# Modulation weights of the prompt attention split into two fp32r parts

**Profile.** The page is one execution under the profiler, slowest core; times in us unless marked ns, Lnnn a source line. Parts: engine busy times, 40 slices in busy tenths (PEclk is TensorE's granted clock), DMA queues, the critical chain, the costliest instruction groups (busy, mean ns, idle before and its releaser), DMA issues. The chain is left out here.

```text
span 1789.0 us, 28600 instructions
## 1 busy us (share of the span) xinstructions
PE 1642.5 (92%) x11737; PEld 1452.2 (81%) x11737; DVE 775.8 (43%) x1391; ACT 537.5 (30%) x914; POOL 190.9 (11%) x185
## 2 busy tenths in 40 slices
PE   3999999999999998969789899889997999999996
PEld 2599999999999988758664454459997999999995
DVE  1145545546546432343343334344445544444224
ACT  3243433333433422100023223333333322232222
POOL 0003123223223220210000000000002000000000
PEclk9899999999999997878779899999998999999997
DMA  5431230330331316169333343345222224332321
GB/s 180 138 95 56 64 107 24 95 97 28 101 95 31 115 45 171 53 179 290 102 93 105 116 131 122 123 156 195 84 82 61 81 76 123 95 94 67 98 66 48
DMA packets 233001, 182.57 MB, mean 102 GB/s; under 512 B 8726, under 2 KB 225295, under 8 KB 232681
## 3 DMA queue, kind: packets, MB, share of 16 engines
q1 hardware_dynamic: 211434, 166.02, 30.7%
q10 hardware_dynamic: 21440, 14.77, 2.7%
HBM read 166.31 MB, written 23.02 MB: 106 GB/s over the span
## 5 line engine op out<-in xcount | busy, mean ns | idle before, releaser
L744 PE MATMUL dn_pg<-proj_xh,dn_wh 128*128 128x260 f32 x960 | 200.7, 290 | 6.6 <-DVE dn_wl L1055 6.2
L744 PE MATMUL dn_pg<-proj_xh,dn_wl 128*128 128x260 f32 x960 | 199.3, 289 | 0.0
L744 PE MATMUL dn_pg<-proj_xl,dn_wh 128*128 128x260 f32 x960 | 198.2, 288 | 0.0
L2427 PE MATMUL ff_ps<-ff_xh,mixers_ff_wh 128*128 128x266 f32 x704 | 146.0, 289 | 12.1 <-DVE ff_xl L2565 7.6
L744 PEld LDWEIGHTS dn_pg<-proj_xh,dn_wh 128*128 128x128 f32 x960 | 148.3, 190 | 8.2 <-DVE dn_wl L1055 7.5
L744 PEld LDWEIGHTS dn_pg<-proj_xh,dn_wl 128*128 128x128 f32 x960 | 148.4, 190 | 0.0
L744 PEld LDWEIGHTS dn_pg<-proj_xl,dn_wh 128*128 128x128 f32 x960 | 148.4, 190 | 0.0
L2427 PE MATMUL ff_ps<-ff_xh,mixers_ff_wl 128*128 128x266 f32 x704 | 145.4, 288 | 0.0
L2427 PE MATMUL ff_ps<-ff_xl,mixers_ff_wh 128*128 128x266 f32 x704 | 145.0, 288 | 0.0
L2427 PEld LDWEIGHTS ff_ps<-ff_xh,mixers_ff_wh 128*128 128x128 f32 x704 | 111.5, 191 | 13.2 <-DVE ff_xl L2565 8.1
L2427 PEld LDWEIGHTS ff_ps<-ff_xh,mixers_ff_wl 128*128 128x128 f32 x704 | 111.4, 191 | 0.0
(11 more groups left out here) (500 smaller groups left out, 3278.1 us busy)
## 6 DMA issues: line engine op xcount, KB each, us to landing
all_ring<-in_w_gu SPq DMA_DIRECT2D x44, 512.0 KB, 5.2
all_ring<-in_w_in SPq DMA_DIRECT2D x32, 512.0 KB, 6.5
att_ada<-in_w_ada SPq DMA_DIRECT2D x16, 1024.0 KB, 5.3
dn_xs<-in_w_in SPq DMA_DIRECT2D x24, 512.0 KB, 3.8
ff_deep<-in_w_down SPq DMA_DIRECT2D x7, 1408.0 KB, 6.6
fr_ada<-in_w_ada SPq DMA_DIRECT2D x8, 1024.0 KB, 8.7
all_ring<-in_cache_sel_kv SPq DMA_DIRECT2D x64, 128.0 KB, 2.2
all_ring<-in_cache_win_kv SPq DMA_DIRECT2D x16, 512.0 KB, 6.3
```

The source lines that it names most:

```text
L744: last = pe.matmul(pg[:, j, c, 0:HALF], w[:, j, k, :], x[:, k, c * HALF:(c + 1) * HALF], start=(k == 0 and term == 0), stop=(k == KD - 1 a ...
L2427: last = pe.matmul(ps[:, bank(u), c, 0:HX], w[:, j, k, :], x[:, k, c * HX:(c + 1) * HX], start=(k == 0 and w is wh and x is xh), stop=(k = ...
```

**Timings so far.**

| | us |
|---|---|
| time, median of three | 1793.72 (1791.76 to 1796.52) |
| span of the profiled execution | 1789.0 |
| TensorE busy in it | 1642.5 (92%) |
| DVE busy | 775.8 (43%) |
| ACT busy | 537.5 (30%) |
| attention steps, stretch 915 to 1195: TensorE busy | 255.11 of 280.00 |
| the same stretch: DVE busy | 111.41 |
| the same stretch: ACT busy | 91.23 |

**Reference program.**

```python
mod = jnp.einsum('bd,de->be', jax.nn.silu(c), P['w_ada']) + P['b_ada']
sh1, sc1, gt1, sh2, sc2, gt2 = [m[:, None, :] for m in jnp.split(mod, 6, axis=-1)]
...
o_b, win_new = _nsa(q_nsa, g_nsa, kv_nsa, q_pos, nsa_past, P['cmp_pe'], P['cmp_w1'], P['cmp_w2'], rel)
...
x = x + gt1 * _rms(mixed, P['norm_g'][1])
h = _rms(x, P['norm_g'][2]) * (1.0 + sc2) + sh2
gate, up = jnp.split(h @ P['w_gu'], 2, axis=-1)
x = x + gt2 * _rms((jax.nn.silu(gate) * up) @ P['w_down'], P['norm_g'][3])
```

**Patch.** The eight stationary blocks of `cT` (9 columns) become one fp32r operand `cTr` of 128 columns: 9 with the high part, 9 with the rest, the others zero. The weights of a slot are split by ACT (a copy to fp32r, four pieces of 128 x 512) and DVE (the difference, four pieces) into `ada_h` and `ada_ls`. TensorE multiplies `cTr` with both, 16 fp32r products a slot, into 128 rows of PSUM, of which 18 are kept; the transposition adds the two halves by a stacked identity `fold`. The next DMA waits for the last difference instead of the product. The split stands at the end of even steps, the products in odd steps, and the transposition in the even step after.

```diff
--- before.py
+++ after.py
@@ -1506,7 +1506,11 @@
     HALF_N = N // 2
     with Phase(nc, "att") as ph:
         ada = ph.sb("ada", [P, KD, 256])
-        rows = ph.sb("rows", [NMOD, 256])
+        ada_h = ph.at("ada_h", [P, KD, 256], st["kv_at"], F32R)
+        ada_ls = [ph.at(f"ada_l{n}", [P, KD // 2, 256], st["kv_at"] + m * T * 4, F32R) for n, m in enumerate((6, 10))]
+        cTr = ph.sb("cTr", [P, KD, P], F32R)
+        rows = ph.sb("rows", [2 * NMOD, 256])
+        fold = ph.sb("fold", [2 * NMOD, NMOD])
         lg = ph.sb("lg", [P, 2, 2, TP])
         PT = ph.sb("PT", [P, 2, NCH, TP])
         nm, sm, rc = (ph.sb(n, [P, 2, 2]) for n in ("nm", "sm", "rc"))
@@ -1537,7 +1541,7 @@
         pL = ph.ps("pL", [P, TP])
         pC = pX[:, 0:G * NCH * KV * NBLK].rearrange("p (g i k n) -> p g i k n", g=G, i=NCH, k=KV)
         pCT = pO[0:2 * NBLK, :]
-        pM = pX[0:NMOD, 0:256]
+        pM = pX[:, 0:256]
         pMT = pX[:, 256:256 + 2 * NMOD].rearrange("p (j n) -> p j n", n=NMOD)
         pV = pL[0:NR, 256:512]
         pg0, pq0, pb0 = pT[0:NR, 0, 0, 0:3 * H], pT[0:NR, 1, 0, :], pT[0:NR, 1, 1, :]
@@ -1552,6 +1556,8 @@
             "c_done", "c_logits", "c_max", "c_less", "c_exp", "c_sum", "c_ready", "c_turned", "c_kept", "vcm_ready")
         ada_in, ada_done, ada_kept, ada_turned, ada_added, modulated = sems(
             "ada_in", "ada_done", "ada_kept", "ada_turned", "ada_added", "modulated")
+        fold_in, c_zeroed, c_high, c_low, ada_high, ada_low = sems(
+            "fold_in", "c_zeroed", "c_high", "c_low", "ada_high", "ada_low")
         table_in, zeroed, q_ready, qm_ready, scalars_done, own_done, own_read, step, lq_max, lq_exp, lq_ready = sems(
             "table_in", "zeroed", "q_ready", "qm_ready", "scalars_done", "own_done", "own_read", "step", "lq_max", "lq_exp",
             "lq_ready")
@@ -1562,6 +1568,7 @@
         mod, par, cT = st["mod"], st["par"], st["cT"]
         FIRST, SLOTS = 2 * KD, 2 * KD
         SUB = NB * KV
+        PIECES = 4
         block = ph.block()
         keys = {0: 4, 1: 8}
 
@@ -1599,14 +1606,16 @@
 
             def load_modulation(slot):
                 if slot:
-                    sp.wait_ge(ada_done, slot + START)
+                    sp.wait_ge(ada_low, PIECES * slot + START)
                 load_ada(sp, io, ada[:], FIRST // 2 + slot, ada_in)
 
             sp.dma_start(table[:], io["page_table"].rearrange("b n -> (b n)").unsqueeze(0)).then_inc(table_in, 16)
             load_modulation(0)
+            for n in range(2):
+                sp.dma_start(fold[n * NMOD:(n + 1) * NMOD, :], io["consts"][0:NMOD, K_ID:K_ID + NMOD]).then_inc(fold_in, 16)
             sp.wait_ge(table_in, 16 + START)
             for n in range(-2, N):
-                if n >= 0 and n % 2 == 0 and n // 2 + 1 < SLOTS:
+                if n >= 0 and n % 2 == 1 and n // 2 + 1 < SLOTS:
                     load_modulation(n // 2 + 1)
                 if n + 2 < N:
                     for t in consumed_at(n + 2):
@@ -1619,6 +1628,7 @@
 
         @block.gpsimd
         def _(e):
+            e.memset(cTr[:].bitcast(F32), 0.0).then_inc(c_zeroed, 1)
             e.memset(qm[:], 0.0).then_inc(zeroed, 1)
             e.memset(PTm[:], 0.0).then_inc(zeroed, 1)
 
@@ -1653,20 +1663,23 @@
                 last.then_inc(c_turned, 1)
 
             def modulation(slot):
-                pe.wait_ge(ada_in, 16 * slot + 16 + START)
+                pe.wait_ge(ada_low, PIECES * (slot + 1) + START)
                 if slot:
                     pe.wait_ge(ada_added, slot + START)
                 else:
                     pe.wait_ge(c_logits, 2 + START)
+                    pe.wait_ge(c_low, 1 + START)
                 for k in range(KD):
-                    last = pe.matmul(pM, cT[:, k, :], ada[:, k, :], start=(k == 0), stop=(k == KD - 1))
+                    pe.matmul(pM, cTr[:, k, :], ada_h[:, k, :], start=(k == 0), stop=False)
+                    last = pe.matmul(pM, cTr[:, k, :], ada_ls[k // 4][:, k % 4, :], start=False, stop=(k == KD - 1))
                 last.then_inc(ada_done, 1)
 
             def turn_modulation(slot):
                 pe.wait_ge(ada_kept, slot + 1 + START)
+                if slot == 0:
+                    pe.wait_ge(fold_in, 32 + START)
                 for j in range(2):
-                    last = pe.matmul(pMT[:, j, :], rows[:, j * P:(j + 1) * P], consts[0:NMOD, K_ID:K_ID + NMOD],
-                                     start=True, stop=True)
+                    last = pe.matmul(pMT[:, j, :], rows[:, j * P:(j + 1) * P], fold[:], start=True, stop=True)
                 last.then_inc(ada_turned, 1)
 
             def values(m):
@@ -1754,10 +1767,10 @@
                     request_scores(br, 2 * q - 1)
                 if q == NB + 2:
                     request_turns(br)
-                if n % 2 == 0:
+                if n % 2:
                     modulation(n // 2)
-                else:
-                    turn_modulation(n // 2)
+                elif n:
+                    turn_modulation(n // 2 - 1)
                 if q < NB:
                     turn_keys(br, 2 * q + 1)
                     request_scores(br, 2 * q)
@@ -1767,6 +1780,7 @@
                 if n < G:
                     compressed(n)
             values(N // NCH - 1)
+            turn_modulation(SLOTS - 1)
             pe.wait_ge(r_out, 2 + START)
             pe.transpose(pK[:, 0:NR], acc[:], consts[0:NR, K_ID:K_ID + NR]).then_inc(out_turned, 1)
 
@@ -1796,7 +1810,14 @@
                 a.wait_ge(ada_done, slot + 1 + START)
                 if slot:
                     a.wait_ge(ada_turned, slot + START)
-                a.activation(rows[:], pM, ACT.Copy).then_inc(ada_kept, 1)
+                a.activation(rows[:], pM[0:2 * NMOD, :], ACT.Copy).then_inc(ada_kept, 1)
+
+            def split_modulation(slot):
+                a.wait_ge(ada_in, 16 * slot + 16 + START)
+                a.wait_ge(ada_done, slot + START)
+                for i in range(PIECES):
+                    part = slice(i * KD // PIECES, (i + 1) * KD // PIECES)
+                    a.activation(ada_h[:, part, :], ada[:, part, :], ACT.Copy).then_inc(ada_high, 1)
 
             def keep_keys(br, j):
                 J = SUB * br + j
@@ -1805,6 +1826,8 @@
                     a.wait_ge(l_done, J - 1 + START)
                 a.activation(KT[:, 1], pK[:], ACT.Copy).then_inc(kt_kept[1], 1)
 
+            a.wait_ge(c_zeroed, 1 + START)
+            a.activation(cTr[:, :, 0:NMOD], cT[:], ACT.Copy).then_inc(c_high, 1)
             a.wait_ge(lq_max, 1 + START)
             a.activation(lq[:], lq[:], ACT.Exp, bias=mx[:, 2:3], accum_out=sx[:, 2:3]).then_inc(lq_exp, 1)
             a.wait_ge(c_less, 1 + START)
@@ -1816,10 +1839,12 @@
                 if n + 1 < N:
                     exps(n + 1)
                     scale(n + 1)
-                if n % 2 == 0:
+                if n % 2:
                     keep_modulation(n // 2)
                 if q < NB:
                     keep_keys(br, 2 * q + 1)
+                if n % 2 == 0:
+                    split_modulation(n // 2)
                 if n < G:
                     a.wait_ge(c_turned, n + 1 + START)
                     a.activation(pcT[:, n], pCT, ACT.Copy).then_inc(c_kept, 1)
@@ -1874,6 +1899,14 @@
                 v.wait_ge(ada_turned, slot + 1 + START)
                 v.tensor_tensor(mod[:, m:m + 2, :], pMT, over(par[:, m:m + 2], NMOD), ALU.add).then_inc(ada_added, 1)
 
+            def split_modulation(slot):
+                for i in range(PIECES):
+                    part = slice(i * KD // PIECES, (i + 1) * KD // PIECES)
+                    v.wait_ge(ada_high, PIECES * slot + i + 1 + START)
+                    low = slice(i * KD // PIECES % 4, i * KD // PIECES % 4 + KD // PIECES)
+                    v.tensor_tensor(ada_ls[i * KD // PIECES // 4][:, low, :], ada[:, part, :], ada_h[:, part, :].bitcast(F32), ALU.subtract)\
+                        .then_inc(ada_low, 1)
+
             def keep_keys(br, j):
                 J = SUB * br + j
                 v.wait_ge(kt_turned, J + 1 + START)
@@ -1915,6 +1948,8 @@
                 v.tensor_tensor(acc[:], part[:], acc[:] if br else pL[0:NR, 0:P], ALU.add).then_inc(r_out, 1)
 
             kvm = consts[0:NR, K_KVM:K_KVM + KV]
+            v.wait_ge(c_high, 1 + START)
+            v.tensor_tensor(cTr[:, :, NMOD:2 * NMOD], cT[:], cTr[:, :, 0:NMOD].bitcast(F32), ALU.subtract).then_inc(c_low, 1)
             v.tensor_copy(qc[:].rearrange("p (b h) -> p b h", h=H), qT[:, :, TP:T].rearrange("p h b -> p b h")).then_inc(q_ready, 1)
             v.wait_ge(zeroed, 1 + START)
             for k in range(KV):
@@ -1972,8 +2007,10 @@
                     keep_keys(br, 2 * q)
                 if n + 1 < N:
                     factor(n + 1)
-                if n % 2:
-                    modulation(n // 2)
+                if n % 2 == 0:
+                    if n:
+                        modulation(n // 2 - 1)
```

(3 more changed lines are left out.)

**Estimate beforehand.** The prediction took TensorE to be nearly always busy in the prompt attention. Its terms, -5 - 20 + 10 + 28 - 3 = +10 us, gave 1804 us, range 1790 to 1816.

**Effect.** Slower: a run takes 1.7% more time than it did.

The changed kernel takes 1824.65 us (median of four, 1817.76 to 1826.23); the kernel before, in the same comparison, 1795.12 us. The ratio is 1.0167 with a 95% interval of 1.0141 to 1.0193: slower by 29.5 us, about 1.7%.

A forecast was written before the change was run, and what follows sets the result against it.

The forecast's parts named there:

- the later chain in the odd steps: Odd steps: DVE's added subtractions bring the chain to the next turn about 2 us later, giving back about 10 us.
- The product: TensorE, each slot: sixteen fp32r products replace eight fp32 ones, 3.62 to about 3.3 us, about 5 us saved in all.
- The even steps' lost cover: Even steps lose 3.62 us of cover for other chains: 1 to 3 us of new waits in each of 16, 28 us together.
- The odd steps: The product moved there covers an estimated 20 us of TensorE's waits, of which the later chain gives back about 10.
- The operand: Padded operand for TensorE's products: padding keeps the weight load; no time was forecast for making it.
- The clock: Slow clock after the 4.51 us wait, six transposes 1.54 us against 0.87: may be avoided in part, about -3 us.
- The reason given for the opposite outcome: Even steps' chains end early enough for the keys' work to cover them: new waits 12 us, about 1787 us; faster 0.17.

**Why the prediction was wrong.**

The forecast was 1804 us, with a range of 1790 to 1816; slower was the likeliest way and came true, but the size was three times as large (29.5 us against 10 us) and outside the range. The step that failed is the price of the later chain in the odd steps, forecast at 10 us given back. The main cause is the place of the split on ACT: its copies stand behind ACT's scaling at the end of the even step, DVE stands in its queue for them (29.9 us in 16 waits), and so what TensorE needs from DVE comes late. With ACT's copies alone moved ahead of its exponentials the changed kernel took 1801.2 us instead of 1824.7 us: 23.5 us, most of the loss. TensorE's waits for the low part went from 10.3 us to none, those for the requests' keys from 13.3 to 7.9 us and those for the scaled logits from 36.3 to 31.9 us, and 43.3 us of the steps instead of 58.1 us ran at the low clock. So the waits for the scaled logits, the largest of TensorE's waits, are a small part of it: they are 36.0 us also in the kernel with both engines' parts spread, which took 1800.6 us.

Here is such a step end in the timeline of the changed kernel (step 14 to 15):

```profile
1067.33 1.34 ACT L1802 ACTIVATE att_lg<-att_lg,att_rc 128x512 f32<-128x512 f32 x2 [0.43 <-DVE att_rc L1888]
1068.57 2.19 ACT L1820 ACTIVATE att_ada_h<-att_ada 128x512 fp32r<-128x512 f32 x4
...
1068.72 1.09 PE L1653 MATMUL att_pT<-all_consts,att_lg 128*128 128x128 f32 x8 [1.88 <-ACT att_lg L1802]
1069.22 2.50 DVE L1907 TENSOR_TENSOR att_ada_l<-att_ada,att_ada_h 128x512 fp32r<-128x512 f32 x4 [1.84 <-ACT att_ada_h L1820]
...
1071.63 1.22 DVE L1895 COPY att_PT<-att_pT 128x1024 f32<-128x1024 f32 x1
...
1071.77 0.58 PE L1673 MATMUL att_pX<-att_ada_h,att_cTr 128*128 128x256 f32 x1 [1.51 <-DVE att_ada_l L1907]
...
1072.77 0.42 DVE L1877 SCALAR_TENSOR_TENSOR att_lg<-att_pS,nsp_bias 128x256 f32<-128x256 f32 x1
...
1077.49 6.00 PE L1696 MATMUL att_pO<-att_PT,nsp_vtok 128*128 128x512 f32 x16
```

ACT scales until 1068.67 and copies until 1070.76. DVE, idle for 1.84 us, can begin at 1069.22 and subtracts until 1071.72, though the transposes it has to keep were done by 1069.81. The keep, and the logits behind it, begin 1.8 us late. TensorE waits 1.51 us for the low part, after 1.88 us for the scaling, and what follows runs slower: the granted clock is 0.50 from 1071.77 to 1077.49 and 0.76 during the sixteen values products, which take 6.00 us where they took 4.58 us in the kernel before.

Term by term:

- **The product, forecast 5 us saved.** This term was mis-sized, in the other direction. The forecast divided the busy time of a group of fp32r products by their number, 200.7 us / 960 = 0.209 us. But a product's record lasts 0.28 us and the next one, often of another group, starts 0.12 us after it; the busy times of interleaved groups overlap and must not be divided. A slot measured 2.1 us, not 3.3 us, so the sixteen slots save 24 us of TensorE's work (16 x 1.53). In the kernel with the product in even steps and a well placed split, doing the sixteen products twice, about 30 us of work, cost 12.8 us. By that share the saving is worth 10 to 13 us of the time, which is an estimate.
- **The even steps' lost cover, forecast 28 us.** About right: TensorE's idle time in them rose from 3.7 to 29.1 us, by 25.4 us.
- **The odd steps, forecast 20 us of waits covered and 10 us given back.** The first part was about right: with fp32 products moved to odd steps and nothing split, their waits fell by 15.2 us, and that kernel took 1809.8 us, 14.0 us more than before. The second is the step that failed. In the changed kernel these waits are at 27.4 us, 24.8 us above the kernel with the move alone and not 10; with the split spread they are at 7.1 us, so some 20 us of it are the place of the split. The forecast had the 2 us delay of the chain, but only as a delay of the turn. It left out that the copy of the keys (7.7 us of waits with the move alone, 13.1 us in the changed kernel) and the product itself, which needs the last piece (9.8 us), wait for the same queue, and that the price is higher where both meet: a late split cost 14.0 us with the products in even steps and 26.1 us with them in odd ones.
- **The operand, forecast nothing.** The term was missing. The memset, copy and subtraction ahead of DVE's first copy keep TensorE idle for 5.19 us, where it had no wait before; with the operand made later the changed kernel took 1818.3 us, 6.3 us less.
- **The clock, forecast 3 us saved.** The sign was wrong. The waits spread rather than vanished, and the time at the low clock in the steps went from 25.9 to 58.1 us. At half the clock the 32 us more are worth at most 16 us, which is an estimate. Filling waits of the changed kernel with useless products brought the low clock down to 22.7 us and took 8.2 us off. How much of the clock's cost lies within the terms above stays open.

From 1795.8 us, the kernels form a chain, each step of which was run: the cheaper product with a spread split and an operand off the path, -13.8 us (1782.0); the product moved to odd steps, +10.2 (1792.2); the operand on the path, +8.4 (1800.6); ACT's copies and DVE's subtractions put late, +24.0 (1824.7). The prices depend on the order, and each is good to some 3 us: the operand is 8.4 us there and 6.3 us at the changed kernel, and by the ratios to the kernel before the four are -12, +12, +6 and +24 us.

The reason given for the opposite outcome, that the even steps' chains end early, was not borne out: the new waits there were 25 us, not 12. A split placed where its engines are idle was not enough by itself: with it and the operand off the path, but the products still in odd steps, the kernel was level with before (ratio 1.0001, 0.9983 to 1.0019). With the products back in even steps as well it was 13.8 us below.

**What to carry to other kernels.**

Where work is added to engines that are mostly idle, ask for each queue what stands behind it and what it waits for there: a cheap instruction that waits for another engine blocks everything after it. Here the same copies cost nearly nothing ahead of the exponentials (3 us against doing no split) and 24 us behind the scaling. Filler work on the bottleneck engine is worth as much as the waits it covers: moving the fp32 products alone from even to odd steps filled 15 us of waits and opened 26 us of others. The cost of a pipelined product is the distance between starts in the timeline; busy time by group, divided by the count, overstated it here (0.209 us against 0.12 us), since groups interleave.

**What the runs showed of the hardware.**

- An fp32r product of 256 columns costs TensorE 0.12 us although its record lasts 0.28 us, also when each one loads 128 columns of weights (188 ns a load in the records, behind the products). Eight fp32 products take 3.62 us, 0.45 us each, 3.8 times as much. The Trainium skill, "TensorE: Matmul & The Clock Gate", section "Back-to-back issue gap", puts the isolated gap, without the time for a weight load, at N / 2.4 + 2.5 ns, 109 ns for 256 columns; the trace has 0.12 us, near it. Its section "Single matmul latency" puts one bf16 product at (398 + N) / 2.4, 273 ns; the median record of the fp32r products in the 1782.0 us kernel is 281 ns. The forecast's 0.209 us is neither of the two.
- The granted clock is worth running useless work for. In the kernel of 1782.0 us (products in even steps, split and operand well placed) six transposes behind a wait of 4.51 us took 1.54 us, at a granted clock of 0.53; with 32 products of no use in that wait, and more in its neighbours, they took 0.87 us at 1.00, and the kernel 1771.9 us. Of the two levels, 1.2 and 2.4 GHz, the steps then spent 3.2 us at the lower one, against 30.2 us. The Trainium skill, same page, section "HAM oscillation — how this bites in real kernels", describes waits that send TensorE back to the low level; the trace agrees with 0.53 behind the wait of 4.51 us.
- More work made steps shorter: with the products done twice in the even steps, the odd steps lost 6.6 us. A wait was 1.6 us instead of 3.5 us, and the step behind it ran at a granted clock of 1.00 and not 0.77, 11.3 us instead of 14.5 us.
